# One reciprocal for each attention block, mask strips loaded through GpSimd's queue, the first down slabs loaded apart, and four PSUM banks for the down projection, in a decoder layer on eight cores

**Profile.** One profiled execution on the slowest core, in us unless ns is written; L12 is line 12 of the kernel. 1 busy time (PEld: TensorE's weight loads), 2 busy tenths in 40 slices (PEclk: granted clock), 3 DMA queues, 4 the chain that ended last, 5 costly groups with the idle time before them and its releaser, 6 DMA issues.

```text
span 3294.7 us, 55308 instructions; the slowest of 8 cores (3271.7 to 3294.7 us)
## 1 busy us (share of the span) xinstructions
PE 3139.7 (95%) x20347; PEld 1806.2 (55%) x20347; DVE 1390.0 (42%) x2201; ACT 1308.0 (40%) x2150; POOL 268.2 (8%) x427
## 2 busy tenths in 40 slices
PE   5899998999788899999999999999999999999999
PEld 2344443444555566666666665444566666665444
DVE  4354542443899944444444444000144444442000
ACT  4335442345889842234444444000144444441000
POOL 1123220000000013310000000000000000000000
PEclk8999999999999999999999999999999999999999
DMA  8443438021877455544444444667344444464654
GB/s 190 129 153 126 131 101 154 27 72 37 239 203 210 165 134 162 176 108 78 77 73 73 74 87 84 166 138 148 82 74 74 74 76 77 78 109 92 139 129 94
DMA packets 124085, 380.01 MB, mean 115 GB/s; under 512 B 15408, under 2 KB 65968, under 8 KB 105392
## 3 DMA queue, kind: packets, MB, share of 16 engines
q0 software_dynamic: 29792, 185.22, 30.6%
q1 hardware_dynamic: 94032, 191.26, 19.2%
HBM read 473.06 MB, written 67.51 MB: 164 GB/s over the span
## 4 chain that ended last, share of the span: by engine, by line
PE 83%; DMA 6%; DVE 4%; issue 3%; ACT 3%; SPq 1%; DVEq 0%; ACTq 0%; POOL 0%; POOLq 0%
PE pp L1422 36%; PE pp L1435 18%; PE pp L1399 6%; PE pp L531 5%; PE pp L523 5%; PE pp L555 3%; PE pp L545 3%; DMA raw<-strip 3%; PE pp L1058 2%; ACT PT L1102 2%; PE pp L1040 2%; DMA xr<-xT 1%; DMA wub<-w_up 1%; DVE PT L1136 1%; DVE PT L1150 1%
## 5 line engine op out<-in xcount | busy, mean ns | idle before, releaser
L1422 PE MATMUL pp<-H,wub 128*128 128x343 bf16 x8448 | 1239.2, 310 | 13.2 <-DMA wub<-w_up 8.8
L1422 PEld LDWEIGHTS pp<-H,wub 128*128 128x128 bf16 x8448 | 824.6, 98 | 427.6 <-issue 14.4
L1475 ACT ACTIVATE uy<-pp 128x343 f32<-128x343 f32 x528 | 241.9, 458 | 959.2 <-PE pp L1422 941.3
L1435 PE MATMUL pp<-gT,wdb 128*128 128x512 bf16 x2816 | 610.0, 380 | 4.7 <-DVE rt L1538 4.7
L1525 DVE SCALAR_TENSOR_TENSOR uy<-uy,sb_cw,uy 128x1024 f32<-128x1024 f32 x176 | 226.1, 1285 | 661.7 <-ACT uy L1477 661.7
L1435 PEld LDWEIGHTS pp<-gT,wdb 128*128 128x128 bf16 x2816 | 275.9, 98 | 338.2 <-issue 7.3
L1477 ACT ACTIVATE uy<-pp,sb_cb,sb_cw 128x343 f32<-128x343 f32 x528 | 334.4, 633 | 0.0
L1102 ACT ACTIVATE PT<-pp,sb_bias 128x1024 bf16<-128x1024 f32 (+1 forms) x320 | 310.9, 1059 | 38.2 <-PE pp L1040 37.5
L1538 DVE TENSOR_TENSOR rt<-pp,rt 128x512 f32<-128x512 f32 x64 | 44.2, 692 | 560.7 <-PE pp L1435 539.0
L1058 PE MATMUL pp<-vh,PT 128*128 128x129 bf16 x2368 | 191.3, 220 | 45.7 <-DVE PT L1150 26.4
L1528 DVE SCALAR_TENSOR_TENSOR uy<-uy,sb_cw,uy 128x1024 f32<-128x1024 f32 x176 | 226.1, 1285 | 19.1 <-DVE uy L1525 0.9
(11 more groups left out here) (118 smaller groups left out, 2439.7 us busy)
## 6 DMA issues: line engine op xcount, KB each, us to landing
wub<-w_up POOLq DMA_DIRECT2D x88, 1024.0 KB, 9.3
wdb<-w_down POOLq DMA_DIRECT2D x32, 1408.0 KB, 10.8
xr<-xT SPq DMA_DIRECT2D x64, 512.0 KB, 8.4
xt<-xto SPq DMA_DIRECT2D x48, 343.0 KB, 3.6
x_s<-x1r POOLq DMA_DIRECT2D x24, 686.0 KB, 5.1
rt<-x_s SPq DMA_DIRECT2D x32, 514.5 KB, 5.4
out<-rt SPq DMA_DIRECT2D x32, 512.0 KB, 11.2
mrow<-mk_s SPq DMA_DIRECT2D x8, 1920.0 KB, 9.5
```

The costliest lines, as they stand in the source:

```text
L1422: ins = pe.matmul(ps[b][:, 0:CH], wub[x % 2][:, gv, dc, :], H[:, dc, CH * c:CH * c + CH], start=(dc == 0), stop=(dc == 15))
L1435: ins = pe.matmul(ps[6 + v % 2][:], wdb[y % 2][:, j, :], gT[:, j, 512 * c:512 * c + 512], start=(j == 0), stop=(j == NJ - 1))
L1475: act.activation(out=ub[i][gv][:, CH * c:CH * c + CH], in_=ps[b][:, 0:CH], func=AF.Copy).then_inc(s_ue, 1)
```

**Timings so far.**

| | before |
|---|---|
| time, median of 3 runs | 3303.1 us |
| lowest run | 3298.93 us |
| profiled execution: time / span of its slowest core | 3295.75 / 3294.7 us |
| spans of the 8 cores | 3271.7 to 3294.7 us |
| busy, share of the span: TensorE / VectorE / ScalarE | 95% / 42% / 40% |
| stage 2 (831 to 1189 us, 358 us): TensorE / VectorE / ScalarE busy | 306.6 / 322.5 / 315.5 us |
| granted TensorE clock, mean | 0.988 of full |

**Reference program.**

```python
def reference(x, attn_norm_g, w_in, q_norm_g, k_norm_g, rel_bias, pool_w, pool_scale,
              w_out, ffn_norm_g, w_up, conv_w, conv_b, w_down):
    ...
        h = rms_norm(x, attn_norm_g[l])
        proj = h @ w_in[l]                       # 2048 -> 4096
        q, k, v, p = jnp.split(proj, ...)
        q = rms_norm(heads(q), q_norm_g[l])      # 8 heads of 128
        k = rms_norm(heads(k), k_norm_g[l])
        a = moba_attention(q, k, heads(v), rel_bias)   # own block of 256 keys and the 3 best past blocks
        m = multiscale_pool(p, pool_w[l], pool_scale[l])
        x = x + jnp.concatenate([a, m], axis=-1) @ w_out[l]
        x = x + conv_ffn(rms_norm(x, ffn_norm_g[l]), w_up[l], conv_w[l], conv_b[l], w_down[l])

def conv_ffn(h, w_up, conv_w, conv_b, w_down):
    u = h @ w_up                                 # 2048 -> 2 * 5632
    ...                                          # causal convolution of width 3 over time
    return (jax.nn.silu(gate) * val) @ w_down
```

**Change tried.** The strip loads are issued by GpSimd instead of SyncE, start behind unit 20 instead of 8, and each is issued right behind the Exp before it, with 8/3 units to its own Exp. The three small tables (gmask, own, corr) are loaded by SyncE behind unit 112 instead of behind the last K/V unit. In attention the normalising step of a block takes one reciprocal over both accumulator banks, behind the block's last pair, instead of one for each bank, the first of which came behind the last pair but one; TensorE's wait for the memsets moves from its first score to its first product with V. In the tail the first two down slabs of each half are loaded at up slabs 14 and 28 instead of both at slab 40, and the down products rotate through banks 6, 7, 4, 5 instead of 6 and 7.

```diff
+        after(20, ("bl", 0))
         for j in range(40):
-            after(8 + 3 * j, ("bl", j))
-            after(10 + 3 * j, ("bs", j))
+            after(20 + 8 * (j + 1) // 3, ("bs", j))
+            if j < 39:
+                after(20 + 8 * (j + 1) // 3, ("bl", j + 1))
+        after(112, ("tables",))
...
@@ stage 1, prog_sp
-                elif st[0] == "bl":
-                    j = st[1]
-                    if j:
-                        sp.wait_ge(s_bs, j)
-                    sp.dma_start(out=raw[:], in_=strip_d[j // 5, :, 384 * (j % 5):384 * (j % 5) + 384]).then_inc(d_bl, 16)
...
-                elif st[0] == "late":
+                elif st[0] == "tables":
                     sp.wait_ge(s_mm, last_u[6, 3] + 1)
                     sp.wait_ge(s_cp, 4)
...
@@ stage 1, prog_pool
+                elif st[0] == "bl":
+                    j = st[1]
+                    if j:
+                        pool.wait_ge(s_bs, j)
+                    pool.dma_start(out=raw[:], in_=strip_d[j // 5, :, 384 * (j % 5):384 * (j % 5) + 384]).then_inc(d_bl, 16)
...
@@ stage 2
             if m in slot_end:
-                for b in range(2):
-                    late.setdefault(min(m + 1, NP - 1), []).append(("nr", slot_end[m], m, b))
+                late.setdefault(min(m + 1, NP - 1), []).append(("nr", slot_end[m], m))
...
         def prog_pe():
-            pe.wait_ge(s_vz, 6)
             for st in steps:
...
+                    if m == 0:
+                        pe.wait_ge(s_vz, 6)
...
-                                pe.wait_ge(s_nr, 4 * f - 2 + 2 * (t // 2))
+                                pe.wait_ge(s_nr, 3 * f - 1 + t // 2)
...
                 elif st[0] == "nr":
-                    _, f, m, b = st
-                    dve.wait_ge(s_pv, m + b)
-                    if f >= 4 and b == 0:
+                    _, f, m = st
+                    dve.wait_ge(s_pv, m + 1)
+                    if f >= 4:
                         dve.wait_ge(s_tp, (f - 4) // 2 + 1)
-                    dve.reciprocal(out=rec[f % 2][:, 2 * b:2 * b + 2], in_=acc[:, b, :, 128]).then_inc(s_nr, 1)
-                    dve.wait_ge(s_nr, 4 * f + 2 * b + 1)
-                    dve.tensor_tensor(out=on[f % 4][:, 2 * b:2 * b + 2, :], in0=acc[:, b, :, 0:128],
-                                      in1=rec[f % 2][:, 2 * b:2 * b + 2].unsqueeze(2).to_broadcast([128, 2, 128]),
-                                      op=ALU.mult).then_inc(s_nr, 1)
+                    dve.reciprocal(out=rec[f % 2][:].rearrange("p (b t) -> p b t", b=2), in_=acc[:, :, :, 128]
+                                   ).then_inc(s_nr, 1)
+                    dve.wait_ge(s_nr, 3 * f + 1)
+                    for b in range(2):
+                        dve.tensor_tensor(out=on[f % 4][:, 2 * b:2 * b + 2, :], in0=acc[:, b, :, 0:128],
+                                          in1=rec[f % 2][:, 2 * b:2 * b + 2].unsqueeze(2).to_broadcast([128, 2, 128]),
+                                          op=ALU.mult).then_inc(s_nr, 1)
...
@@ tail
+        DB = (6, 7, 4, 5)
...
-                    if j == 40:
-                        load_wd(16 * Gf)
-                        load_wd(16 * Gf + 1)
+                    if j in (14, 28):
+                        load_wd(16 * Gf + (j - 14) // 14)
...
+                        if x == NJ and b in (4, 5):
+                            pe.wait_ge(s_da, 27 + b)
...
-                    if v >= 2:
-                        pe.wait_ge(s_da, v - 1)
+                    if v >= 4:
+                        pe.wait_ge(s_da, v - 3)
+                    if v == 32 * Gf + 2:
+                        pe.wait_ge(s_y0, 6 * NJ * (Gf + 1))
...
-                        ins = pe.matmul(ps[6 + v % 2][:], wdb[y % 2][:, j, :], gT[:, j, 512 * c:512 * c + 512],
+                        ins = pe.matmul(ps[DB[v % 4]][:], wdb[y % 2][:, j, :], gT[:, j, 512 * c:512 * c + 512],
```

More of the change, by code:

```diff
@@ L1062, in prog_pe @@
                     _, g, r = st
-                    pe.wait_ge(s_nr, 8 * g + 8)
+                    pe.wait_ge(s_nr, 6 * g + 6)
                     ring_free(r)
@@ L1537, in prog_dve @@
                     dve.wait_ge(s_dm, v + 1)
-                    dve.tensor_tensor(out=rt[y % 4][:, c0:c0 + 512], in0=ps[6 + v % 2][:], in1=rt[y % 4][:, c0:c0 + 512],
+                    dve.tensor_tensor(out=rt[y % 4][:, c0:c0 + 512], in0=ps[DB[v % 4]][:], in1=rt[y % 4][:, c0:c0 + 512],
                                       op=ALU.add).then_inc(s_da, 1)
```

**Predicted.** TensorE, busy 95% of the span, was taken as the bound, so only its single waits could be won: 16 + 2.5 - 2 + 8 + 4.7 = 29 us, 3303 to 3275 us, range 3259 to 3297 us.

**After the run.** Change in run time: -0.74%.

The changed kernel takes 3275.0 us (median of all 5 runs) against 3303.1 us before; the ratio is 0.9926, with a 95% interval of 0.9910 to 0.9942. Runs in which one die was held at a lower clock are left out of this ratio and of every time and range from here on: what is left of before lies between 3295.6 and 3303.1 us, of after between 3273.4 and 3275.0 us. So the gain is 24 us (0.74% of 3299 us), between 19 and 30 us, within 2%.

The account below looks back on a forecast made before the run.

Parts of the forecast that it names:

- a sum of 29 us: Whole kernel: 16 + 2.5 - 2 + 8 + 4.7 = 29 us won, so 3303 becomes 3275 us.
- The tail, forecast 8 + 4.7 us: Tail: one down slab at a time hides 8 of 8.8 us of up-weight waits; four banks remove the 4.7 us residual-add wait.
- Stage 1, forecast 16 us: Stage 1: 5.3 us wait goes, 9 us of the 11.5 us wait, about 2 us lower clock; 16 us in all.
- The 5.3 us wait of TensorE for an evacuation of K: Stage 1, near 110 us: put down to strip loads; goes entirely, since no strip is loaded before unit 20.
- the 11.5 us wait at the pooling branch: Stage 1, 544 to 556 us: ScalarE stood at strip Exps and tables came last; 9 us of it counted as won.
- the wider spacing: Stage 1: last strips have 8/3 units instead of 2, though queued behind weight loads on GpSimd and possibly still late.
- Attention with the memsets ahead of it, forecast a net gain of 0.5 us: Stage 2: 2.5 us won by moving the memset wait, less 2 us net lost by the merged reciprocal.
- The merged reciprocal: Attention: VectorE loses 32 reciprocals of 165 ns, 5.3 us, but the first bank's multiply loses its overlap; net loss 2 us.
- The bound of 9 us: Attention: 425 ns multiply now comes behind the last pair in 21 of 32 blocks, 9 us at most.
- The 2.5 us for the moved wait for the memsets: Start of stage 2: moving TensorE's wait for the memsets gives about 2.5 us.
- The strongest case named for no gain: Strips behind 1 MB weight loads stall ScalarE; block ends cost 16 us; gives back 27 us, about 3304 us; no chance stated.

**Why the prediction was right.**

The forecast was 3275 us, by a sum of 29 us; measured were 3275.0 us and a gain of 24 us (19 to 30). The main cause of the outcome is that single waits of TensorE went in two places, about 14 us in stage 1 and 13 us in the MLP, less 6 us that attention lost. That the total came out to the microsecond is luck: every part that missed gave less than was counted, and the start of the sum, 3303.1 us, was the highest time of the kernel before, whose other runs lie between 3293.7 and 3300.2 us. (3303 less 29 is also 3274, not 3275.)

**The tail, forecast 8 + 4.7 us: right.** In the mean of the cores the two up phases became 9.2 us shorter and the first down phase 3.6 us. With both down slabs loaded at slab 40 again, the kernel took 3284.6 us and waited again for up weights, 5.0 to 8.7 us on each core; with two banks for the down products again, it took 3277.8 us and the first down phase 307.2 us instead of 303.6. Before the change a pair of 1.4 MB slabs was issued right behind one up slab, so the next up slab landed 19.05 us after its issue; one slab at a time leaves no wait for weights on any core. The four banks work since the first residual add waited for its operand behind the twelve loads of H (the input of the second half's up products), and TensorE could not start its third product before that add.

**Stage 1, forecast 16 us, measured 14 us by the first Q unit, but not from the parts named.** The 5.3 us wait of TensorE for an evacuation of K, near 107 us, was put down to a strip load and was to go. It did not: it is 6.9 us on the slowest core after, and the chain of waits of the kernel after puts it behind a store of K issued among the x loads:

```profile
75.54 29.71 DMA kT_s<-stg
```

It was no strip load before the change either. The timeline of the slowest core of the kernel before has the same store ahead of that evacuation, and the strip load ahead of another wait of TensorE, for the squares (sqb) that ScalarE makes:

```profile
105.95 0.75 DVE L710 SCALAR_TENSOR_TENSOR stg<-pp,sb_gqk,rr 128x512 bf16<-128x512 f32 x1 [11.54 <-DMA kT_s<-stg]
...
112.89 0.61 ACT L672 ACTIVATE sx<-raw,sb_nb 128x384 bf16<-128x384 f32 x1 [12.90 <-DMA raw<-strip]
...
114.25 0.38 PE L573 MATMUL pp<-sqb,sb_ones_b 128*128 128x512 bf16 x1 [2.13 <-ACT sqb L625]
```

All eight cores of the kernel before show both. The wait for the squares was 0.9 to 5.8 us, 3.6 us in their mean, and it is gone on every core after; the wait for the evacuation of K grew by 1.1 us in the mean. These two make up most of the 2.8 us by which the first V unit comes sooner, and the forecast had the sign of that term right for a wait that it did not name. Single cores scatter there, between 119 and 126 us before and between 111 and 124 us in the kernels with the change.

Another 4.3 us were won before the first pooling unit, which the forecast did not count: ScalarE stood 15.8 to 22.6 us at strip loads between 270 and 310 us on each core before, and at most 1.6 us after. Of the 11.5 us wait at the pooling branch 9 us were counted, and 6.7 us came in the mean of the cores, for a load of the pooling weights now holds TensorE up to 3.4 us behind it. Over the same stretch, 495 to 560 us, the granted clock rose from 0.90 to 0.97 of full on the slowest cores, with fewer idle gaps in it.

Two edits make these 6.7 us, and each is needed. With the strip loads alone put back on SyncE's queue pooling took 146.3 us instead of 141.3; with the tables alone put back it took 148.6; before the change it was 148.0. The first sum of the branch needs both ScalarE's evacuation, which stood behind the strips, and the tables. The forecast did name both. It expected the wider spacing to help and the queue to hurt a little, and there it was the wrong way round: with the old places but GpSimd's queue the time was 3272.1 to 3273.2 us, no worse than the changed kernel's 3273.4 to 3275.0. What the queue does is to set an order: one strip load goes ahead of a weight burst (four loads of 0.5 MB, where the forecast had 1 MB loads). A strip load issued behind such a burst took 10 to 15 us to land, on SyncE's queue as on GpSimd's, and one issued just ahead of it about 4. The Trainium skill's page "DMA: Bandwidth & Descriptors", section "Queues, rings and completion order", says that a DMA engine takes turns between the queues that have work, a packet at a time. The traces agree in so far as a queue of its own did not keep the strip load clear of the burst; the turns themselves no run here shows.

**Attention with the memsets ahead of it, forecast a net gain of 0.5 us, measured a loss of 6.2 us: the step that missed.** The merged reciprocal was counted at -2 us net, 5.3 us of saved reciprocals against some 7 us of lost overlap. The mechanism was right and the size was off: with two reciprocals put back alone, attention took 357.4 us instead of 362.9 and the kernel 3264.7 and 3267.3 us. VectorE's wait for TensorE ahead of the reciprocals went from 4.3 to 19.7 us, 15.4 us more, where 9 us was taken as the most. Against that, VectorE's busy time in attention fell by 5.3 us (322.5 to 317.2 us) and its other idle time by 5 us, which leaves the stage some 5 us longer. The bound of 9 us counted only the multiply (425 ns) in the 21 blocks that already waited. But the first reciprocal (165 ns) had also run under the last pair, and so had the idle tenth of a microsecond between the two (6.7 us ahead of 64 multiplies), together 0.695 us; by an estimate from these, 21 to 24 such places are 14.6 to 16.7 us. The 2.5 us for the moved wait for the memsets did not show either: the first score waited 2.0 us for the end of stage 1 in place of 2.7 us for the memset, and the way from the first Q unit to the first score did not shorten (149.1 and 149.6 us).

So in the means of the cores stage 1 gave 13.8 us of the 16 forecast, attention with the memsets took 6.2 us where 0.5 us was to come back, the tail gave 12.8 us of 12.7, and the output projection took 1.1 us that nobody counted: 19 us instead of 29. The strongest case named for no gain was strips that stall behind the weights, and half a microsecond of TensorE for each block's end. (Its 27 us given back would make 3302 us, not 3304.) The last two strips did keep ScalarE 16.1 and 14.3 us on the slowest core, but TensorE's wait behind them was 1.5 us; the blocks' ends cost 5.7 us instead of 16.

**What to carry to other kernels.**

When small operations of an in-order engine are merged, ask what the earlier of them ran under: here 4.7 us of reciprocals were saved and 15.4 us of waiting bought. A wait for two producers goes only when both come early, so undo each part alone before one of them is called useless: here the strips' queue put back alone cost 5.0 us of pooling and the tables' place put back alone 7.3 us, of 6.7 us that both had won. A prefetch of large slabs is best put one at a time where the queue has slack, not in a pair in front of a stream with a deadline.

**What the runs showed that was not expected.**

A strip load of 192 KB landed in about 3 us by the median of all 40, but in 10 to 15 us where it was issued behind a burst of four 0.5 MB weight loads, whichever queue it was on. Three tables of 136, 136 and 32 KB took 2.5 to 2.9 us at 555 us in the kernel before, but 11.7 to 12.6 us when issued at 538 to 540 us, while weight loads were under way. For such loads the moment of issue mattered more than their size.

The wait of TensorE near 107 us that looked like a strip load's was a store's: the wait named what ended it, VectorE's evacuation, and only the line of VectorE before it named the transfer. The longest idle time of ScalarE in that stretch, 12.9 us for a strip load, ended 7 us later and belonged to another wait.

A reciprocal of 128x4 took 180 ns and one of 128x2 165 ns, so merging two saved 150 ns for each block.
